# Feed-forward and down weights in 1 MB transfers of 32 neighbouring rows, dealt to every fourth partition

### What does this kernel compute?

```python
h    = rmsnorm(x, norm_mix_pre)
proj = h @ w_in                                   # 2048 x 5136
c_a, c_g, z, xbc, dt_raw = split(proj)
u = silu(layernorm(causal_conv31(c_a * sigmoid(c_g))))
y = gated_rmsnorm(ssd_chunked(silu(causal_conv4(xbc)), softplus(dt_raw)) + D * xs, z)
x = x + rmsnorm(concat([u, y]) @ w_out, norm_mix_post)          # 2048 x 2048
h = rmsnorm(x, norm_ffn_pre)
f = (silu(h @ w_gate) * (h @ w_up)) @ w_down      # 2 x (2048 x 5632), 5632 x 2048
x = x + rmsnorm(f, norm_ffn_post)
```

### What does the change do?

Every wide unit from the feed-forward on comes as four transfers of 32 neighbouring rows of the array in place of two of 64 alternate rows. Quarter i goes to partitions i, i+4, i+8, ..., so row i * 32 + r lands in partition 4 * r + i. Each pair of quarters shares a slot's semaphore. The pace is kept by bytes: a transfer waits until at most 6 MB are under way, itself included (`words` and `UNDER_WAY` count float32), with smaller limits for the last five. The channels are dealt in the same way on chip: VectorE writes `h_row` and `hidden` in dealt order, so that their transposes fit the partitions, and the gain of the feed-forward's norm is loaded a second time in that order, by four small transfers of ScalarE's queue. The last 128 columns of the third pass keep their order, as the weights that meet them come by rows 0 to 127.

```diff
--- before.py
+++ after.py
@@ -57,6 +57,10 @@
 SLOTS = 8
 SQ_ACT = 1088
 FLIGHT = 3
+QUARTERS = 4
+PQ = P // QUARTERS
+UNDER_WAY = 1536 * 1024
+TAIL_UNDER_WAY = [512 * 1024, 640 * 1024, 768 * 1024, 1024 * 1024, 1280 * 1024]
 GLU_K = STEP // (2 * DC)
 GLU_UNITS = KC // GLU_K
 C_K = STEP // (GROUPS * P)
@@ -157,6 +161,7 @@
         seen = keep("seen", [P, OWN])
         delta = keep("delta", [P, OWN])
         skip = keep("skip", [P, HEADS, OWN])
+        ffn_g = keep("ffn_g", [P, KC])
         stat = keep("stat", [P, 36])
         sm = keep("sm", [P, 8, WH, HEADS])
         turn_at = place["at"]
@@ -197,6 +202,7 @@
         multiplied = sem("multiplied")
         x_loaded = [sem(f"x_loaded{i}") for i in range(WH)]
         dtw_loaded, par_loaded, res_loaded = sem("dtw_loaded"), sem("par_loaded"), sem("res_loaded")
+        ffn_g_loaded = sem("ffn_g_loaded")
         post_loaded, post_spread, post_taken, stored = (sem("post_loaded"), sem("post_spread"), sem("post_taken"),
                                                         sem("stored"))
 
@@ -264,11 +270,30 @@
             parts = []
             for q in range(2 if wide else 1):
                 slot = (turn + q) % SLOTS
-                lap[slot] += 1
+                if wide and n >= AT_FFN[0]:
+                    for i in range(2 * q, 2 * q + 2):
+                        lap[slot] += 1
+                        transfers.append((n, slice(i, P, QUARTERS), slice(i * PQ, (i + 1) * PQ), slot, 16 * lap[slot]))
+                else:
+                    lap[slot] += 1
+                    rows = slice(q, P, 2) if wide else slice(0, P)
+                    transfers.append((n, rows, rows, slot, 16 * lap[slot]))
                 parts.append((slot, 16 * lap[slot]))
-                transfers.append((n, slice(q, P, 2) if wide else slice(0, P), *parts[-1]))
             unit_slots.append((turn, parts))
             turn += len(parts)
+
+        def words(t):
+
+            n, rows, _, _, _ = transfers[t]
+            return len(range(P)[rows]) * stream[n][1]
+
+        def must_have_landed(t):
+
+            if transfers[t][0] < AT_FFN[0]:
+                return t - FLIGHT
+            left = len(transfers) - 1 - t
+            under_way = TAIL_UNDER_WAY[left] if left < len(TAIL_UNDER_WAY) else UNDER_WAY
+            return max(m for m in range(t) if sum(words(i) for i in range(m + 1, t + 1)) <= under_way)
 
         def must_be_free(n):
 
@@ -308,15 +333,15 @@
             for h in range(WH):
                 sp.dma_start(x_rows[:, h, :], x_win[h * P:(h + 1) * P, :]).then_inc(x_loaded[h], 16)
             sp.dma_start(dt_cols[:, :, :], w_dt).then_inc(dtw_loaded, 16)
-            for t, (n, rows, slot, landed) in enumerate(transfers):
+            for t, (n, rows, src_rows, slot, landed) in enumerate(transfers):
                 src, size = stream[n]
                 at = unit_slots[n][0] % SLOTS * STEP
                 if t >= FLIGHT:
-                    _, _, earlier_slot, earlier_landed = transfers[t - FLIGHT]
+                    _, _, _, earlier_slot, earlier_landed = transfers[must_have_landed(t)]
                     sp.wait_ge(part_loaded[earlier_slot], earlier_landed)
                 if must_be_free(n) >= 0:
                     sp.wait_ge(multiplied, must_be_free(n) + 1)
-                sp.dma_start(ring[rows, at:at + size], src[rows, :]).then_inc(part_loaded[slot], 16)
+                sp.dma_start(ring[rows, at:at + size], src[src_rows, :]).then_inc(part_loaded[slot], 16)
             sp.wait_ge(out_made, 1)
             sp.dma_start(out, h_row[:, :]).then_inc(stored, 16)
             sp.wait_ge(stored, 16)
@@ -431,6 +456,9 @@
                                ps[:, 4 + SEG_BANKS * h:4 + SEG_BANKS * (h + 1), :].rearrange("p b n -> p (b n)"),
                                ACT.Exp).then_inc(decay_made, 1)
             act.dma_start(post_rows[:, :, :], post).then_inc(post_loaded, 16)
+            for i in range(QUARTERS):
+                act.dma_start(ffn_g[slice(i, P, QUARTERS), :],
+                              params[i * PQ:(i + 1) * PQ, PAT["ffn_g"]:PAT["ffn_g"] + KC]).then_inc(ffn_g_loaded, 16)
             for m in range(2, 8):
                 conv_block_act(m)
 
@@ -700,6 +728,14 @@
                               pcol("gn_w", 0, SB).rearrange("p (j c) -> p c j", j=TILES).unsqueeze(3)
                               .to_broadcast([P, SB // TILES, TILES, OWN]), ALU.mult).then_inc(y_ready, 1)
 
+            def blocks(rows):
+
+                return rows.rearrange("p (b q i) -> p b q i", q=QUARTERS, i=PQ)
+
+            def dealt(rows):
+
+                return rows.rearrange("p (b i q) -> p b q i", q=QUARTERS, i=PQ)
+
             def inverse(n):
                 _, rms, inv = row_stat(n)
                 dve.wait_ge(rms_made, n + 1)
@@ -717,11 +753,12 @@
             dve.wait_ge(res_loaded, 16)
             dve.scalar_tensor_tensor(x_res[:, :], scaled[:, :], inv, x_res[:, :], ALU.mult, ALU.add).then_inc(x_new, 1)
             inv = inverse(1)
-            dve.tensor_scalar(h_row[:, :], x_res[:, :], inv, None, ALU.mult).then_inc(h_scaled, 1)
+            dve.tensor_scalar(dealt(h_row[:, :]), blocks(x_res[:, :]), inv, None, ALU.mult).then_inc(h_scaled, 1)
             dve.wait_ge(h_turned, 1)
+            dve.wait_ge(ffn_g_loaded, 16 * QUARTERS)
             dve.tensor_tensor(h_t[:, :, :].rearrange("p (j c) t -> p c j t", j=TILES),
                               ps[:, HT_BANK, :].rearrange("p (c j t) -> p c j t", j=TILES, t=OWN),
-                              pcol("ffn_g", 0, KC).rearrange("p (j c) -> p c j", j=TILES).unsqueeze(3)
+                              ffn_g[:, :].rearrange("p (j c) -> p c j", j=TILES).unsqueeze(3)
                               .to_broadcast([P, KC // TILES, TILES, OWN]), ALU.mult).then_inc(h_ready, 1)
 
             for i, (_, width) in enumerate(PASSES):
@@ -729,8 +766,12 @@
                 dve.wait_ge(multiplied, (AT_FFN + [AT_DOWN])[i + 1])
                 if i >= 2:
                     dve.wait_ge(hid_turned, i - 1)
-                dve.tensor_tensor(hidden[:, i % 2, 0:width], ps[:, pass_banks(i)[1], 0:width], silu_gate[:, i % 2, 0:width],
-                                  ALU.mult).then_inc(hid_made, 1)
+                whole = width - P if i == len(PASSES) - 1 else width
+                dve.tensor_tensor(dealt(hidden[:, i % 2, 0:whole]), blocks(ps[:, pass_banks(i)[1], 0:whole]),
+                                  blocks(silu_gate[:, i % 2, 0:whole]), ALU.mult).then_inc(hid_made, 1)
+                if whole < width:
+                    dve.tensor_tensor(hidden[:, i % 2, whole:width], ps[:, pass_banks(i)[1], whole:width],
+                                      silu_gate[:, i % 2, whole:width], ALU.mult).then_inc(hid_made, 1)
 
 
             for part in range(2):
@@ -979,7 +1020,7 @@
             def hid_turn(i):
 
                 _, width = PASSES[i]
-                pe.wait_ge(hid_made, i + 1)
+                pe.wait_ge(hid_made, i + 1 if i < len(PASSES) - 1 else i + 2)
                 if i >= 2:
                     pe.wait_ge(hid_ready, i - 1)
                 for b in range(width // P):
```

### Where does the old version spend its time?

How to read it: one execution, slowest core, us unless ns; L and a number is a source line. 1 busy time by engine, 2 the same in 40 slices (tenths; PEclk the granted TensorE clock), 3 DMA queues, 4 the chain that set the end, 5 groups by cost and what they waited for, 6 DMA issues and landing times.

```text
span 605.5 us, 5680 instructions; the slowest of 8 cores (602.4 to 605.5 us)
## 1 busy us (share of the span) xinstructions
PE 361.8 (60%) x2545; PEld 181.9 (30%) x2545; DVE 65.4 (11%) x124; ACT 53.1 (9%) x107; POOL 6.2 (1%) x26
## 2 busy tenths in 40 slices
PE   1999999999935533554346533556454533553355
PEld 1867668587511100111011100112111211322122
DVE  2241011476300100000000000000000000000001
ACT  2242011321410200000000000000000100000000
POOL 3000000000000000000000000000000000000000
PEclk9999999999987787676776777686666687677768
DMA  8999999999999999999999999999999999999994
GB/s 235 330 330 325 345 343 340 334 331 350 339 338 339 340 338 341 343 344 337 344 336 340 337 340 340 334 330 324 343 336 343 343 340 341 349 332 339 346 314 175
DMA packets 10575, 200.49 MB, mean 331 GB/s; under 512 B 1716, under 2 KB 1972, under 8 KB 2488
## 3 DMA queue, kind: packets, MB, share of 16 engines
q1 hardware_dynamic: 10256, 199.63, 97.6%
q10 hardware_dynamic: 296, 0.50, 0.3%
HBM read 199.87 MB, written 0.26 MB: 331 GB/s over the span
## 4 chain that ended last, share of the span: by engine, by line
DMA 98%; SPq 0%; PE 0%; issue 0%; DVE 0%; ACT 0%; DVEq 0%
DMA ring<-in_w_ffn 46%; DMA ring<-in_w_down 21%; DMA ring<-in_w_glu 13%; DMA ring<-in_w_out 6%; DMA ring<-in_w_blocks 3%; DMA ring<-in_w_z 3%; DMA ring<-in_w_c 3%; DMA ring<-in_w_last 2%; DMA ring<-in_w_end 1%; SPq L319 0%; SPq L309 0%; DVE h_row L743 0%; PE ps L931 0%; ACT sq_work L484 0%; SPq L310 0%
## 5 line engine op out<-in xcount | busy, mean ns | idle before, releaser
L999 PE MATMUL ps<-ring,h_t 128*32 128x512 f32 (+1 forms) x768 | 129.3, 840 | 136.5 <-DMA ring<-in_w_ffn 136.5
L999 PEld LDWEIGHTS ps<-ring,h_t 128*32 128x32 f32 x768 | 35.3, 156 | 228.5 <-issue 228.5
L931 PE MATMUL ps<-ring,hid_t 128*32 128x256 f32 x704 | 61.2, 519 | 68.0 <-DMA ring<-in_w_down 65.8
L822 PE MATMUL ps<-x_t,ring 128*128 128x256 f32 x384 | 84.6, 380 | 0.0
L822 PEld LDWEIGHTS ps<-x_t,ring 128*128 128x128 f32 x384 | 72.6, 190 | 12.1 <-issue 2.5
L931 PEld LDWEIGHTS ps<-ring,hid_t 128*32 128x32 f32 x704 | 31.1, 148 | 97.7 <-issue 89.3
L732 DVE TENSOR_TENSOR hidden<-ps,silu_gate 128x512 f32<-128x512 f32 (+1 forms) x3 | 1.9, 647 | 265.0 <-PE ps L999 265.0
L800 PE MATMUL ps<-ring,x_t 128*64 128x512 f32 x128 | 28.3, 595 | 0.0
L512 ACT ACTIVATE silu_gate<-ps 128x512 f32<-128x512 f32 (+1 forms) x3 | 1.7, 563 | 241.0 <-PE ps L999 241.0
L931 PE MATMUL ps<-ring,y_t 128*32 128x512 f32 x64 | 10.5, 818 | 15.4 <-DMA ring<-in_w_out 15.4
L615 DVE SCALAR_TENSOR_TENSOR xs_t<-x_pad,par,xs_t 128x256 f32<-128x256 f32 x24 | 11.6, 484 | 45.8 <-ACT x_pad L415 45.2
(11 more groups left out here) (154 smaller groups left out, 138.8 us busy)
## 6 DMA issues: line engine op xcount, KB each, us to landing
ring<-in_w_ffn SPq DMA_DIRECT2D x32, 2048.0 KB, 18.6
ring<-in_w_down SPq DMA_DIRECT2D x20, 2048.0 KB, 18.4
ring<-in_w_ffn SPq DMA_DIRECT2D x16, 1536.0 KB, 14.0
ring<-in_w_glu SPq DMA_DIRECT2D x8, 2048.0 KB, 19.3
ring<-in_w_out SPq DMA_DIRECT2D x8, 2048.0 KB, 19.3
ring<-in_w_blocks SPq DMA_DIRECT2D x6, 2048.0 KB, 19.1
ring<-in_w_z SPq DMA_DIRECT2D x4, 2048.0 KB, 19.4
ring<-in_w_c SPq DMA_DIRECT2D x2, 2048.0 KB, 18.8
```

The lines of the kernel that those rows point to most:

```text
L822: last = pe.matmul(ps[:, block_bank(m), 0:WIN], w[:, b, k, :], x_t[:, k, :], start=(k == 0), stop=(k == KC - 1))
L931: last = pe.matmul(tile(bank, j)[:, 0:width], chunk, w[:, i, j, b, :], start=(first and i == 0), stop=(final and i == len(chunks) - 1))
L999: last = pe.matmul(tile(pass_banks(i)[g], j)[:, 0:width], h_t[:, k, :], w[:, g, j, :], start=(k == 0), stop=(k == KC - 1))
```

### How fast was the old version?

| what | us |
|---|---|
| median of 2 runs | 610.31 (609.93 to 610.69) |
| the profiled execution, its own time | 607.24 |
| its span on the slowest core (core 4) | 605.5 |
| spans of the 8 cores | 602.4 to 605.5 |
| PE busy in the span | 361.8 |
| VectorE, ScalarE busy | 65.4, 53.1 |
| HBM read | 199.87 MB, 331 GB/s over the span |

### Faster or slower?

New time over old: 1.5088, so slower.

The changed kernel takes 919.44 us (median of 11 runs) against 609.49 us for the kernel before (median of 10). The ratio is 1.5088, with a 95% interval of 1.5051 to 1.5125: half as slow again, 310 us more. The spans of the 8 cores are 907.5 to 914.1 us, so every core pays alike.

What follows compares the result with a forecast made beforehand. The prediction took weight transfers to bound the feed-forward and down stages: 134 MB at 338 GB/s, 397 us, less about 3 us for 0.8% more rate, tail 0, from 609 us to 607 us, range 598 to 615.

Steps and rivals of the forecast that it cites:

- The step that failed: Feed-forward and down stages: bytes under way stay 6 MB for large units, and become 6 MB instead of 4.5 in third pass.
- 397 us: Feed-forward and down stages: predicted time to move the 134 MB of weights at 338 GB/s; 1% of rate worth 4 us.
- The tail: Last five transfers: limits equal what three in flight give, so the closing 12.24 and 4.94 us stay; sum 0.
- The transfers bound the kernel where the change acts: Feed-forward and down stages: weight transfers bind; feed-forward matmuls idle 136.5 us on weights against 129.3 us of work.
- The bytes and the packets' length stayed: Weight transfers: bytes, row length and hence packet length stay the same, while the number of transfers goes from 68 to 136.
- The ceiling of about 340 GB/s common to all forms: Weight and input transfers: 338, 337 and 326 GB/s whatever the form; row length, pitch and neighbourhood hardly show.
- The strided writes of VectorE: VectorE's strided writes were said to lie beside the weight transfers that bind, so not to affect the time.
- The 0.8% of rate, 3 us,: Feed-forward and down weights: gain allowed for reads lying closer together and landing in finer steps, about -3 us.
- The way to the slow side that was named,: Weight transfers: neighbouring rows and twice the completions are dearer, adding 15 us, giving 625 us; slower by over 2%: 0.10.

### Why was the prediction wrong?

The prediction was 607 us, 598 to 615, no change beyond 2%; the measured time is 919.44 us.

**The main cause.** From the feed-forward on, the changed kernel has one transfer of weights under way at a time, and the DMA engines idle in between. The code that picks the transfer to wait for takes the latest that its limit allows, and that is always the one just ahead. With that put right (`min` for `max`, so 6 MB under way, and a semaphore for each of the two quarters of a slot), and all the dealing kept, the kernel took 598.8 us beside 598.2 us for the kernel before, ratio 1.000 (0.9974 to 1.0026). With the kernel before put on one transfer at a time, and no dealing, it took 760.6 us beside 597.5 us. With the dealing, the same two semaphores and two transfers under way the changed kernel took 657.6 us beside 598.2 us.

**The step that failed** was "what is under way: still 6 MB for the large units, 6 MB in place of 4.5 MB in the third pass". It takes the 6 MB of `UNDER_WAY` as what the expression in `must_have_landed` lets through. That expression returns t - 1 each time, so 1 MB is under way, and 0.75 MB in the third pass. That was the only large term, and the sum had it as unchanged. Its price: a transfer alone takes 5.2 us for 1 MB and 4.6 us for 0.75 MB, so 104 x 5.2 + 32 x 4.6 = 688 us where the prediction had 397 us, 291 us more. The chain of waits has 11 us more where the last output transfer must land ahead of the first of the feed-forward, which was issued at 190.81 us in place of 180.19, and 5 us more in the tail: in all 307 of the 309 us between the spans.

The Trainium skill, "DMA: Bandwidth & Descriptors", in its section on the anatomy of one DMA, gives a transfer issued by GpSimd about 2 us of fixed cost, most of it waiting for the confirmation of the last byte, plus its bytes at 436 GB/s. By that, 1 MB alone is an estimated 4.4 us. Here SyncE issues the transfers, and the trace has 5.2 us, with 1.6 us in which no packet moves. It agrees that there is a fixed cost beside that of the bytes, but puts most of it elsewhere: a median of 1.2 us passes from the issue to the first packet, and 0.3 us from the end of the last packet to the landing. The measured figures are the ones to use.

**The tail** failed by the same step: its limits were read as the 2, 2.5 and 3 MB that three transfers give, worth 0. They do not bind either, and the end of the chain of waits, from the landing of the last quarter on, took 22.5 us where the last two pieces of the chain before took 17.2 us.

**What held.** The transfers bound the kernel where the change acts: the idle time of the DMA engines grew by 320 us, the time of the packets fell by 11 us, and the difference is the 309 us between the spans. The bytes and the packets' length stayed, and the packets' time in sum nearly so (591 us and 580 us). The ceiling of about 340 GB/s common to all forms held with 6 MB under way: the dealt quarters of neighbouring rows ran at 332 to 347 GB/s, the alternate rows at 334 to 342. (The prediction read 324 to 350 GB/s in every slice but the first and the last; the last but one has 314, which changes nothing in its sum.) The strided writes of VectorE lie beside the path: the two wide products into `hidden` went from 0.69 to 1.06 us each and `h_row` from 0.49 to 0.68 us, and the kernel with the pace put right has the 1.06 us as well and is no slower for it.

**The 0.8% of rate, 3 us,** that was allowed for closer reads and finer landings did not appear: with the pace put right the kernel took the time of the kernel before, and the interval of 0.26% either way, 1.6 us, leaves no room for it.

**The way to the slow side that was named,** neighbouring rows and twice the completions as the dearer form with 625 us, is not what happened: the same form with 6 MB under way costs nothing. Twice the transfers did matter, but only because each was waited for alone.

### What carries over to other kernels?

In a stream of transfers that bounds a kernel, the number of bytes under way is the first term to work out, by putting one transfer's numbers through the code that paces it; a limit with a sensible name and value says nothing until one sees which transfer the wait falls on. In a profile, landings that get quicker while the rate and the DMA share fall are the mark of too little under way (1 MB landed in 18.4 us at 346 GB/s with 6 MB under way, and in 5.2 us at about 200 GB/s alone), and the queue's share times the span (here 580 us against 591 us) tells at once whether packets got dearer or engines stood idle. Whoever lets two transfers overlap that used to be serial must also see to it that a wait still tells which has landed: the kernel with the pace put right gives the two quarters of a slot a semaphore each. The Trainium skill, "DMA: Bandwidth & Descriptors", "Why a DMA increments its semaphore by 16 and not by 1", asks for one semaphore for each transfer in flight; no run here shows what happens otherwise.

### What did the runs show of the hardware?

One transfer at a time, with all 8 cores at work, landed in 3.4 us for 0.5 MB, 4.6 us for 0.75 MB, 5.2 us for 1 MB, 6.7 us for 1.5 MB and 8.1 us for 2 MB. The silent stretch between two transfers, 1.58 to 1.62 us in the median for each size from 0.75 to 2 MB, did not depend on their size; 1.2 to 1.3 us of it lie ahead of the first packet. Two transfers of 1 MB under way moved 316 GB/s, one of 2 MB 255 GB/s: at the same 2 MB under way, two that cover each other's start (1.7 us of silence in all, where one at a time has 123 us) are better than one. With one 2 MB transfer under way a packet of 32 KB took a median of 1.21 us, with one of 1 MB 1.32 us, with 6 MB under way 1.49 us: a transfer alone is quicker byte for byte while it runs, and the rate is lost between transfers.
